# Transposing probabilities over three PSUM banks and multiplying by the values over one

## What was changed

For the first attention the transposes go over banks 4, 5 and 7, and a chunk waits for the copy of the chunk three before it. The products with the values all go to bank 6, and the first product of a pair of heads waits until the pair before it has been drained. The second attention keeps banks 4 and 5 and its bank 6.

```diff
             def turn(s):
                 for c, chunk in enumerate(turn_chunks(L, s)):
                     no = chunk_no(L, s) + c
-                    if no - 2 in bank_of:
-                        chunk_copied(pe, L, *bank_of[no - 2])
+                    turns = len(TURN_BANKS[L.name])
+                    if no - turns in bank_of:
+                        chunk_copied(pe, L, *bank_of[no - turns])
...
-                        tr = pe.transpose(ps[0:width, 4 + no % 2, P * x:P * x + P], L.p[:, s % 3, at:at + width], ident)
+                        tr = pe.transpose(ps[0:width, turn_bank(L, no), P * x:P * x + P], L.p[:, s % 3, at:at + width], ident)
...
-                if qt == 0 and L is LA and it >= 2:
-                    pe.wait_ge(L.o_drained, it - 1)
-                if qt == 0 and L is LB and it:
+                if qt == 0 and it:
                     pe.wait_ge(L.o_drained, it)
...
-                        mm = pe.matmul(ps[64 * half:64 * half + 64, out_bank(L, it), P * qt:P * qt + P], v,
+                        mm = pe.matmul(ps[64 * half:64 * half + 64, OUT_BANK, P * qt:P * qt + P], v,
...
-        def out_bank(L, it):
-            return 6 + it % 2 if L is LA else 6
+        OUT_BANK = 6
+        TURN_BANKS = {"a": (4, 5, 7), "b": (4, 5)}
+
+        def turn_bank(L, no):
+            return TURN_BANKS[L.name][no % len(TURN_BANKS[L.name])]
...
-            src, dst = bank(4 + (chunk_no(L, s) + c) % 2), L.pt[:, s % 2, 512 * c:512 * c + P * len(chunk)]
+            src, dst = bank(turn_bank(L, chunk_no(L, s) + c)), L.pt[:, s % 2, 512 * c:512 * c + P * len(chunk)]
...
-                         bank(out_bank(L, it)).rearrange("p (a t) -> p a t", a=TT)[:, :, ::-1]).then_inc(L.o_drained, 1)
+                         bank(OUT_BANK).rearrange("p (a t) -> p a t", a=TT)[:, :, ::-1]).then_inc(L.o_drained, 1)
```

## The computation

```python
    s = jnp.einsum('bsgrd,bngd->bgrsn', q, k_cmp).astype(jnp.float32) * scale
    p, denom, _ = masked_softmax(s + bias_c, dist_c >= 0)
    p_cmp = p / jnp.maximum(denom, 1e-30)
    o_cmp = jnp.einsum('bgrsn,bngd->bsgrd', p_cmp, v_cmp.astype(jnp.float32))
...
    o = g[..., 0:1] * o_cmp + g[..., 1:2] * o_sel + g[..., 2:3] * o_win
    return o.reshape(B, S, D_MODEL).astype(h.dtype) @ w_out
```

## The kernel as it stood

| quantity | value |
|---|---|
| median of three runs | 3101.03 us (3096.98 to 3105.33) |
| the profiled execution | 3100.35 us, span 3098.1 us |
| granted TensorE clock from 1690 to 1855 us, where the first attention lies | 1.00 |
| busy from 1690 to 1855 us (165 us) | TensorE 147.22, VectorE 136.04, ScalarE 131.95, GpSimd 53.22 us |
| four steps, one pair of heads, in the middle of it | 1763.50 to 1783.33 us on the chain that ended last |

### One profiled run, no edit

The page is one execution under the profiler, slowest core; times in us unless marked ns, Lnnn a source line. Parts: engine busy times, 40 slices in busy tenths (PEclk is TensorE's granted clock), DMA queues, the critical chain, the costliest instruction groups (busy, mean ns, idle before and its releaser), DMA issues.

```text
span 3098.1 us, 34637 instructions
## 1 busy us (share of the span) xinstructions
PE 2804.3 (91%) x11696; PEld 1771.8 (57%) x11696; DVE 1947.5 (63%) x5035; ACT 872.3 (28%) x1664; POOL 1184.5 (38%) x838
## 2 busy tenths in 40 slices
PE   9898999977778877799998989999999989999998
PEld 3345444422223322344457668887888767788876
DVE  8956777787888887777668875443022177544411
ACT  4731111111111111111112873222132167522222
POOL 5303333444434442443320334444444334344442
PEclk9999999999999999999999999999999999999999
DMA  4128999999999998999984112222222222122222
GB/s 129 49 95 358 421 418 413 403 422 420 421 422 421 421 422 354 404 420 420 416 357 146 44 53 94 96 95 95 95 86 91 72 82 79 48 95 95 97 93 74
DMA packets 128350, 715.31 MB, mean 231 GB/s; under 512 B 15750, under 2 KB 19990, under 8 KB 62375
## 3 DMA queue, kind: packets, MB, share of 16 engines
q0 software_dynamic: 74352, 543.06, 42.4%
q1 hardware_dynamic: 52792, 168.10, 16.1%
q10 hardware_dynamic: 1072, 2.47, 0.2%
HBM read 711.24 MB, written 2.34 MB: 230 GB/s over the span
## 4 chain that ended last, share of the span: by engine, by line
PE 60%; DMA 21%; DVE 10%; ACT 4%; issue 3%; POOL 2%; another core or an unknown queue 0%; SPq 0%; DVEq 0%; ACTq 0%; POOLq 0%
PE ps L528 32%; DMA arena<-in_peer_uv,arena 15%; PE ps L762 12%; DMA ring<-in_peer_uv,arena 4%; PE ps L1864 3%; PE ps L1320 2%; DVE arena L1046 2%; PE ps L793 2%; PE ps L1336 2%; PE ps L1307 2%; PE ps L1925 2%; POOL arena L1108 1%; ACT arena L1358 1%; DMA n<-in_peer_uv,arena 1%; PE ps L709 1%
## 5 line engine op out<-in xcount | busy, mean ns | idle before, releaser
L762 PE MATMUL ps<-arena 128*128 128x512 f32 x1792 | 842.3, 615 | 148.3 <-DVE arena L1057 147.2
L1108 POOL DMA_INDIRECT arena<-in_peer_uv,arena x448 | 469.6, 1048 | 802.6 <-PE ps L762 655.4
L1046 DVE CUSTOM_DVE_ANT_0 arena<-arena,sq 128x1024 f32<-128x1024 f32 x448 | 531.2, 1223 | 246.8 <-DMA arena<-in_peer_uv,arena 244.4
L762 PEld LDWEIGHTS ps<-arena 128*128 128x128 f32 x1792 | 337.2, 195 | 605.7 <-issue 348.1
L406 POOL TENSOR_TENSOR w_lo<-ring,w_hi 128x1024 fp32r<-128x1024 f32 (+1 forms) x156 | 416.2, 2668 | 527.4 <-ACT w_hi L419 527.4
L528 PE MATMUL ps<-n_hi,w_lo 128*128 128x512 f32 x992 | 388.7, 392 | 0.0
L528 PE MATMUL ps<-n_hi,w_hi 128*128 128x512 f32 x992 | 387.9, 391 | 0.7 <-issue 0.4
L528 PE MATMUL ps<-n_lo,w_hi 128*128 128x512 f32 x992 | 385.4, 393 | 0.2 <-DVE n_lo L455 0.2
L910 ACT ACTIVATE arena<-arena,tok_scale 128x2 f32<-128x2 f32 x256 | 75.7, 296 | 1055.6 <-DVE arena L1046 1053.8
L419 ACT CAST w_hi<-ring 128x1024 fp32r<-128x1024 f32 (+1 forms) x156 | 173.8, 1114 | 667.5 <-PE ps L528 667.5
L528 PEld LDWEIGHTS ps<-n_hi,w_hi 128*128 128x128 f32 x992 | 186.2, 188 | 44.6 <-issue 2.6
(11 more groups left out here) (304 smaller groups left out, 4150.1 us busy)
## 6 DMA issues: line engine op xcount, KB each, us to landing
ring<-in_a_up SPq DMA_DIRECT2D x44, 512.0 KB, 3.2
ring<-in_b_up SPq DMA_DIRECT2D x44, 512.0 KB, 3.2
ring<-in_a_in SPq DMA_DIRECT2D x40, 512.0 KB, 7.7
ring<-in_w_q SPq DMA_DIRECT2D x32, 512.0 KB, 8.2
ring<-in_b_q SPq DMA_DIRECT2D x24, 512.0 KB, 3.2
ring<-in_a_down SPq DMA_DIRECT2D x16, 704.0 KB, 3.9
ring<-in_b_down SPq DMA_DIRECT2D x16, 704.0 KB, 3.9
ring<-in_w_in SPq DMA_DIRECT2D x16, 512.0 KB, 3.2
```

Source lines behind the costliest of these rows:

```text
L762: mm = pe.matmul(bank(2 * (tt % 2) + q), diag[:, no % DIAGS, r, :], uvrow[p][r][:, D + 512 * q:D + 512 * q + 512], start=slot + r == 0, st ...
L1046: ins = dve.tensor_tensor_reduce(out=u, in0=u, in1=ntok[:, tt, :], scale=1.0, scalar=0.0, op0=ALU.mult, op1=ALU.add, accum_out=dots[:, p, ...
L1108: pool.indirect_dma_start(uvrow[p][r], None, t["peer_uv"], bass.IndirectOffsetOnAxis(ap=expert_id[:, tt, slot + r:slot + r + 1], axis=0)). ...
```

## Timing with the edit

About level: a run takes 0.3% less time than it did.

The changed kernel takes 3090.10 us (median of 19 runs, 3085.23 to 3094.93) against 3099.38 us of the kernel before (19 runs, 3095.12 to 3106.77). The ratio is 0.997 with a 95% interval of 0.9964 to 0.9976: faster by about 9.3 us, between 7.4 and 11.2 us of 3099.

The account below looks back on a forecast made before the run. TensorE, nearly full in the first attention, was taken as the chain, stopped by ScalarE copies, with VectorE limiting qt 1. Gains of 0.48 + 0.48 + 0.16 = 1.1 us a pair, 9 us for eight, gave 3092 us, range 3086 to 3099.

Parts of the forecast that it names:

- The main cause: First attention: with three banks the third chunk waits for nothing, ending TensorE's stops in the transposes, 9.4 us in all.
- What a stop gives back in qt 2 and 3: Transposes of qt 2 and 3: four move ahead into the stop, shortening the loop by about 0.48 us in each step.
- What it gives back in qt 1: Transposes of qt 1: of TensorE's 0.65 us stop only 0.16 us come back, VectorE's idle time ahead of its copy.
- the prediction's sum: First attention: 0.48 + 0.48 + 0.16 = 1.1 us for a pair of heads; 9 us for eight pairs.
- the rest of the 0.65 us: Qt 1: what remains of TensorE's stop beyond 0.16 us turns into a longer wait for VectorE's scaling.
- The single bank for the products: Products with the values: one bank costs nothing; drain ends at 1776.70, next pair's first product starts at 1777.53.
- The way to a slower end: ScalarE's drain behind the next step's exponentials: about 3 us lost in each of seven pairs, about 3113 us; slower 0.05.
- the terms: Gains for a pair of heads: 0.48 us each in qt 2 and qt 3, 0.16 us in qt 1.
- a rival's total: First attention: TensorE paces it throughout and each stop comes back in full, 9.4 us; no chance given.
- the 163.4 us expected: Stage with the third bank in qt 1 alone: VectorE paces, 0.24 us come back in seven pairs; 19.60 us for four steps.

## Afterwards

### Why the prediction was right, and in one step wrong

The prediction was 3092 us, 9 us less than before; measured were 3090.1 us and 9.3 us less. The loop of the first attention goes over eight pairs of heads, in four steps for each pair, one for each tile of queries (qt 0 to 3). In a step TensorE transposes the probabilities in chunks of four blocks, a bank each, and with two banks the third chunk of qt 1, 2 and 3 had to wait for ScalarE's copy of the first. The main cause is what it named: with a third bank the transposes of qt 2 and 3 no longer stop for a ScalarE copy, and four of them move ahead into the time of that copy. With the third bank used in these two steps alone, the attention took 157.31 us in place of 165.12: 7.8 of the 9.5 us that the whole change takes out of this stage (155.58 us).

- **What a stop gives back in qt 2 and 3.** TensorE stood still for 0.29 us there, and the prediction priced the step not by that but by the four transposes that would run during the copy, 0.48 us. The chain shows 0.49 and 0.50 us. A stop in the trace is shorter than the work that moves into the copy, because the fourth chunk now starts where the third did: in qt 2 the third began 1.36 us behind the first transpose before (1783.33 to 1784.69), and the fourth begins 1.36 us behind it now (1792.56 to 1793.92), just after the copy of the first chunk has ended (1793.87).
- **What it gives back in qt 1.** TensorE stood still for 0.65 us there, and the prediction held that only 0.16 us would come back, since VectorE was nearly as late. The direction held: with the third bank used in qt 1 alone, four steps took 19.58 us in place of 19.83. The size was 0.24 to 0.25 us, and in seven pairs, not in the eight of the prediction's sum. VectorE's copy of the last chunk used to wait for the transposes and began at 1780.67, 0.25 us after its last accumulator read had begun:

```profile
1780.42 0.08 DVE L1381 DVE_READ_ACCUMULATOR2_ANT arena<- 128x1 f32 x1
```

  In the kernel after, with nothing to wait for, the read and the copy begin together at 1789.90:

```profile
1789.90 0.08 DVE L1383 DVE_READ_ACCUMULATOR2_ANT arena<- 128x1 f32 x1
```

  The idle time of 0.16 us was counted from the end of that 0.08 us read, so it left out what waiting had cost in overlap. The row of VectorE's idle time shows only how late TensorE was. TensorE in turn waited for ScalarE's drain, exponentials and copy, which the chain of the kernel before goes over; in the changed kernel this part of the chain is VectorE's alone.
- **Where the rest of the 0.65 us went: the step that failed.** The prediction said that the rest turns into a longer wait for VectorE's scaling, ahead of the transposes of qt 2. That wait stayed: 4.5 us before, 4.2 us after in all, and 0.52 and 0.50 us in the two pairs read closely. The rest went one step earlier, into the score products behind the transposes of qt 1. They write banks that VectorE still reads for the row maxima; the group took 0.86 us before and is spread over 1.46 us after. From the first transpose of qt 1 to the first score product it took 2.08 us before (1778.48 to 1780.56) and takes 1.24 us now (1787.96 to 1789.20); from there to the products with the values 0.79 us before and 1.39 us now. So 0.84 us are gained at the transposes and 0.60 us lost at the scores, and 0.24 us stay. The products with the values then begin 0.68 us after VectorE's copy before (1780.67 to 1781.35) and 0.69 us after it now (1789.90 to 1790.59), so all that follows keeps its place beside VectorE. The prediction named the engine rightly for which TensorE waits in the changed kernel, but not the place of the new wait.
- **The single bank for the products.** The products of a pair gather in a bank that ScalarE drains with one copy, and the prediction held one bank in place of two to be free. With that part of the change alone the ratio was 0.9994 (0.9985 to 1.0003) and the attention took 165.10 us. The drain ends 0.83 us before the product that needs it, and both follow the same transposes, so the margin doesn't shrink when the loop gets faster: in the changed kernel the drain ends at 1786.18 and the product starts at 1787.01. The way to a slower end that the prediction gave, a drain behind the exponentials of the next step, did not happen.
- **The sum.** 1.1 us for a pair was forecast and 1.22 measured; with 0.16 set to 0.24 the terms would have given 1.20 to 1.22. Over the stage, 0.99 us in eight pairs and 0.24 us in seven come to 9.6 us, against 9.54 measured. That the forecast of 9 us came as near is in part luck: 0.16 us was too small and eight pairs were one too many. The stage is 9.54 us shorter and the work behind it follows, so the gain reached the end.

The Trainium skill, Perfetto Trace Analysis, section Optimization Strategy, says that the same gap repeating on the engine that should be saturated can mean that there isn't enough PSUM for the next tile. The trace agrees: the 24 stops of TensorE at the transposes, 9.4 us, are gone with a third bank. But of a stop of 0.65 us in qt 1 only 0.25 us came back, and a stop of 0.29 us in qt 2 and 3 gave 0.5 us.

That the total of the stops, 9.4 us, and the gain of 9.5 us agree is chance. The run with the third bank in qt 2 and 3 alone shows it: it took away stops of 0.59 us a pair, 4.7 us in all, and gained 7.8 us.

### What to carry to other kernels

When a further buffer removes a stop, price it by two numbers, not by the stop: the work that can now run during the copy, and the slack of whatever engine is next in line, on the chain as it will be and not only as it is. A buffer that is drained once per many steps can be given to a ring that turns in every step, if the trace shows the drain ending ahead of its next use and both following the same event. When two parts of a sum happen to match a rival's total, run each part alone.

### What the runs showed of the hardware

In the profiled run with the third bank in qt 1 alone, the granted clock fell once inside the stage. The windows of that run (stretch, us, busy time of PE, PEld, DVE, ACT and POOL, PEclk, DMA share, GB/s):

```profile
1840.00:1845.50 5.50, 3.77 (x44) 2.74 (x42) 5.40 (x24) 5.50 (x21) 2.36 (x4) 1.00 0.01 1
1845.50:1849.00 3.50, 3.16 (x14) 2.37 (x14) 0.36 (x2) 2.64 (x7) 0.39 (x1) 0.55 0.02 5
1849.00:1857.00 8.00, 6.23 (x76) 4.91 (x76) 3.27 (x10) 1.66 (x3) 2.07 (x2) 0.98 0.00 0
```

TensorE had been busy for 3.77 of 5.50 us at full clock; then it was granted 0.55, near the lower of its two levels (1.2 of 2.4 GHz), while it ran the 14 transposes of the last qt 2, and 0.98 again after it. Those transposes, with their stop, took 3.17 us on the chain against 2.25 us in qt 2 before: 0.92 us, about the excess of this stage over the 163.4 us expected (164.27). The stage of the kernels before and after has a granted clock of 1.00 throughout. Why it fell in this run is not shown, and whether it does in every execution of that kernel stays open.
